# Key selection of two blocks moved to block 0's attention and merge, and the first block's table rows spread anew in a hybrid decoder layer

## The chip, the cores and the metric

One core of a Trainium2 chip runs the whole layer. The metric is the device time of one launch in microseconds (us), lower is better. The core has a matrix engine (TensorE, PE in the profile), a vector engine (VectorE, DVE), an activation engine (ScalarE, ACT), a general engine (GpSimd, POOL) whose queue here issues all the indirect gathers, and a queue of plain transfers (SyncE, SP).

## What is computed

512 tokens of width 1024, in blocks of 128, pass through one layer:

```
h      = rmsnorm(x) * (1 + scale1) + shift1            # shift, scale, gate from silu(c) @ w_ada
proj   = h @ w_in                                      # q f i g | q k v | index q, k, weights | gates a, b
ya     = hgrn2(q, f, i, g)                             # gated linear recurrence, 4 heads of 128
I      = sum_h w_h * relu(iq_h . ik)                   # index score of each causal key, 8 heads of 64
sel    = top_k(I, 128)                                 # per query
yb     = attention over sel (8 heads of 64, ALiBi)
x     += gate1 * ((sigmoid(ga) * (ya @ w_a) + sigmoid(gb) * (yb @ w_b)) @ w_out)
h2     = rmsnorm(x) * (1 + scale2) + shift2
# PEER: 8 heads, 16 experts of 16384 per token and head
scores = (h2 @ wq) . subkeys ; e = top16 of sums of two top16 lists ; g = softmax
x     += gate2 * sum_k g_k * gelu(h2 . u[e_k]) * v[e_k]
```

The first block of tokens has 128 causal keys at most, so it needs no selection. For blocks 1 to 3 the top 128 are found by 16 rounds, each of which finds the 8 largest and strikes them out.

## The kernel before

Five instruction streams are written out by hand, one for each engine, and meet at semaphores. PSUM is a ring of six banks for all products: `plan(key, engine)` gives every product ("fill") its number in one global order, with the engine that reads it, and TensorE writes fill k only when fill k-6 has been read. So all engines take the products in the order of the plan.

The stages, in the order of time:

1. The modulation, the projections `att_in`, `qf`, `ig`, the recurrence (fills `kl`, `intra`, `dS`, `o`), all four blocks together.
2. `yaT`, then `heads(0)`: attention of block 0, with the products of its branch gates (`FIRST_GATES`) between the heads. Then block 0's merge (`ya0`, `yb0`, `mT`, `out0`), its `h2`, its queries `q0` and its key scores `sc0`. Two of the five index projections (`idx_in`) stand between `out0` and `h2T`, three behind `sc0`. Packed weight pieces of 1 MB come to them through four small buffers (`w_small`, lanes).
3. Block 0's experts are gathered in **39 quarters**, run by `hook(q)` on TensorE, VectorE and ScalarE at places fixed by tables. Quarter q gathers four rows of `peer_u` (q < 32) and, from q = 6, four rows of `peer_v`, each row 512 KB over 128 partitions, from GpSimd's queue. VectorE does four dot products of u rows (`dots_quarter`, L1634), TensorE adds the v rows of seven quarters ago (`add_quarter`, L1161). Each quarter with q mod 4 = 1 from 5 to 25 holds `find0`, the choice of one head's 16 experts. The rows go through a ring of `RING0` slots in the order of `FIRST_ROWS`: a gather waits until the row `RING0` places ahead of it has been used (`slot_empty`).
4. Beside the quarters blocks 1, 2, 3 are worked off one by one: eight index scores (`I`), the selection in 16 rounds (L1721, L1722) with four quarters (`TOPK_HOOK`), then `heads(b)` with two (`HEAD_HOOK`). Four gate products (`BESIDE[b]`) go with each. Then the branches `ya_wa` and `yb_wb`, `out`, `h2`, and 16 queries with their scores (`qry`, `sc`), for blocks 1 to 3 together. Quarters 22 to 29 lie at branches and `out`, 30 to 38 behind the first nine queries.
5. Blocks 1 to 3: 24 heads of 16 rows. The first two heads have u and v apart: GpSimd gathers 32 u rows (the first eight each wait for the last user of its slot in block 0's ring), then 32 v rows, of which the ninth waits for the last query. After that come 352 double rows of 1 MB (`peer_uv`), L672. VectorE does the dot products (L1816), TensorE the sums (L1331).

The steps of stage 5 that matter below, in the GpSimd stream:

```
if n >= EARLY:
    pool.wait_ge(u_used, n - EARLY + 1)
else:
    kind, head, k = [r for m, r in enumerate(FIRST_ROWS) if m % RING0 == n + 2][-1]
    pool.wait_ge(v0_used, PK * head + k + 1)
```

## Time and profile before

| | us |
|---|---|
| median of 3 runs | 1921.47 (1915.85, 1921.47, 5205.11) |
| the profiled execution | 1920.7 |
| its span, first to last instruction | 1919.0 |

| engine | busy us | share of the span |
|---|---|---|
| TensorE, matmuls | 1511.0 | 79% |
| TensorE, weight loads | 741.2 | 39% |
| VectorE | 1277.1 | 67% |
| ScalarE | 425.3 | 22% |
| GpSimd | 765.0 | 40% |

637.19 MB move in the span, 536.91 MB of them on the queue of the indirect gathers. A share of busy time is a mean over stages that have different limits; the stretches between two points of time tell more. In a row of the stretches the clock column is the granted clock of TensorE as a share of 2.4 GHz, and the DMA column the mean busy share of 16 DMA engines.

### The profile page before, as it was taken

How to read it: one execution, taken by the hardware profiler on the slowest of the kernel's cores; microseconds unless marked ns; L12 is line 12 of the kernel's file. 1: busy time of each engine (PE TensorE's matmuls, PEld its weight loads, DVE VectorE, ACT ScalarE, POOL GpSimd, SP SyncE). 2: the span in 40 equal slices, each digit the busy share in tenths (PEclk: the TensorE clock that was granted, in tenths of full speed). 3: DMA queues.
4: the chain of work that ended last, by engine and by line, in shares of the span. 5: the costliest groups of instructions: out<-in, count | busy, mean ns of one | idle time of the engine just before them, and what ended most of it. 6: DMA issues, size and time to landing. Idle time of an engine off the chain costs nothing.

```text
span 1919.0 us, 15334 instructions
## 1 busy us (share of the span) xinstructions
PE 1511.0 (79%) x4716; PEld 741.2 (39%) x4716; DVE 1277.1 (67%) x3113; ACT 425.3 (22%) x1045; POOL 765.0 (40%) x721
## 2 busy tenths in 40 slices
PE   5999889994638469988969777777877768777777
PEld 2544644852314145754624322222322223323332
DVE  5556322678777965844585777777777778777754
ACT  2214422122112031021132222222222222222211
POOL 0000000354455635744575444444544444444541
PEclk8999989996767769989979999989999998999999
DMA  9842235786576857989899999999999999999995
GB/s 360 304 163 86 88 110 205 276 316 229 209 310 222 329 195 313 399 317 344 312 402 420 421 421 422 420 423 421 422 421 421 422 420 411 415 422 421 414 418 239
DMA packets 121908, 637.19 MB, mean 332 GB/s; under 512 B 15457, under 2 KB 15585, under 8 KB 72161
## 3 DMA queue, kind: packets, MB, share of 16 engines
q0 software_dynamic: 96768, 536.91, 69.6%
q1 hardware_dynamic: 25058, 99.29, 13.7%
q8 instruction: 38, 0.62, 0.1%
q14 instruction: 44, 0.36, 0.0%
HBM read 634.06 MB, written 2.10 MB: 332 GB/s over the span
## 4 chain that ended last, share of the span: by engine, by line
PE 41%; DMA 34%; DVE 15%; issue 4%; POOL 4%; ACT 2%; SPq 1%; DVEq 0%; ACTq 0%; POOLq 0%
PE PS L1040 21%; DMA WR<-in_peer_uv,idx_now 17%; PE PS L1331 12%; DMA MODS<-in_peer_uv,idx_now 9%; DMA FQ<-in_peer_uv,idx_now 4%; DVE WR L1816 2%; PE PS L1161 2%; PE PS L1295 2%; DMA WR<-in_peer_u,AI 2%; POOL WR L672 1%; PE PS L1046 1%; POOL WR L650 1%; DVE VG L1722 1%; DVE selw L1721 1%; POOL WR L636 1%
## 5 line engine op out<-in xcount | busy, mean ns | idle before, releaser
L1331 PE MATMUL PS<-WR,SM 128*128 128x512 f32 x1056 | 497.0, 620 | 147.5 <-ACT SM L993 147.5
L1816 DVE CUSTOM_DVE_ANT_0 WR<-WR,HT 128x1024 f32<-128x1024 f32 x264 | 321.3, 1225 | 164.7 <-DMA WR<-in_peer_uv,idx_now 133.7
L672 POOL DMA_INDIRECT WR<-in_peer_uv,idx_now x232 | 266.2, 1147 | 300.9 <-PE PS L1331 284.5
L1331 PEld LDWEIGHTS PS<-WR,SM 128*128 128x128 f32 x1056 | 200.0, 196 | 442.4 <-issue 236.4
L636 POOL DMA_INDIRECT WR<-in_peer_u,AI x128 | 143.6, 1122 | 205.7 <-DVE onorm L1601 122.3
L650 POOL DMA_INDIRECT WR<-in_peer_v,idx_now x128 | 136.7, 1068 | 180.7 <-PE PS L1161 147.0
L1016 ACT ACTIVATE aw<-aw 128x2 f32<-128x2 f32 x177 | 36.0, 203 | 689.3 <-DVE aw L1816 689.3
L1040 PE MATMUL PS<-HT,WR 128*128 128x384 f32 (+1 forms) x448 | 162.0, 520 | 0.1
L1331 PE MATMUL PS<-FQ,SM 128*128 128x512 f32 x240 | 115.2, 625 | 33.0 <-ACT SM L993 33.0
L993 ACT ACTIVATE SM<-ident,aw 128x128 f32<-128x128 f32 x384 | 130.0, 386 | 32.7 <-DVE aw L1822 19.6
L1040 PE MATMUL PS<-WR,HT 128*128 128x512 f32 (+1 forms) x320 | 128.7, 562 | 0.0
L1040 PEld LDWEIGHTS PS<-HT,WR 128*128 128x128 f32 x448 | 84.7, 191 | 78.4 <-issue 39.4
L672 POOL DMA_INDIRECT FQ<-in_peer_uv,idx_now x60 | 70.9, 1182 | 76.9 <-PE PS L1331 72.5
L1331 PE MATMUL PS<-XR,SM 128*128 128x512 f32 x120 | 67.6, 692 | 43.1 <-ACT SM L993 43.1
L1046 PE MATMUL PS<-ident,T 128*128 128x128 f32 x96 | 23.4, 358 | 98.9 <-ACT T L842 98.9
L1634 DVE CUSTOM_DVE_ANT_0 XR<-WR,MODS 128x1024 f32<-128x1024 f32 x64 | 78.4, 1225 | 30.1 <-DMA WR<-in_peer_u,AI 24.8
L1040 PE MATMUL PS<-FQ,WR 128*128 128x384 f32 x256 | 88.7, 502 | 0.7 <-ACT FQ L720 0.7
L1040 PEld LDWEIGHTS PS<-WR,HT 128*128 128x128 f32 x320 | 61.6, 194 | 63.1 <-issue 61.2
L1634 DVE CUSTOM_DVE_ANT_0 FQ<-WR,MODS 128x1024 f32<-128x1024 f32 x64 | 78.4, 1224 | 10.4 <-DMA WR<-in_peer_u,AI 10.0
L1816 DVE CUSTOM_DVE_ANT_0 FQ<-FQ,HT 128x1024 f32<-128x1024 f32 x60 | 72.5, 1224 | 18.9 <-DMA FQ<-in_peer_uv,idx_now 17.7
L1331 PEld LDWEIGHTS PS<-FQ,SM 128*128 128x128 f32 x240 | 45.5, 197 | 101.4 <-ACT SM L993 51.8
L606 POOL MEMSET SM<- 128x512 f32 x1 | 0.5, 524 | 194.0 <-PE PS L1046 194.0
(307 smaller groups left out, 2070.7 us busy)
## 6 DMA issues: line engine op xcount, KB each, us to landing
WR<-in_w_packed SPq DMA_DIRECT2D x30, 1024.0 KB, 7.6
WR<-in_w_in SPq DMA_DIRECT2D x4, 4096.0 KB, 13.8
XR<-in_w_ada SPq DMA_DIRECT2D x16, 1024.0 KB, 5.3
WR<-in_w_ada SPq DMA_DIRECT2D x4, 2048.0 KB, 13.2
WR<-in_w_out SPq DMA_DIRECT2D x1, 4096.0 KB, 13.1
WR<-in_peer_uv,idx_now POOLq DMA_INDIRECT x232, 18.6
WR<-in_w_in SPq DMA_DIRECT2D x1, 3072.0 KB, 12.6
WR<-in_peer_v,idx_now POOLq DMA_INDIRECT x160, 7.3
```

The source lines that it names most:

```text
L636: pool.indirect_dma_start(row0(number), None, peer_u[0], bass.IndirectOffsetOnAxis(ap=ei0[:, head * PK + k:head * PK + k + 1], axis=0))\
L650: pool.indirect_dma_start(row0(number), None, peer_v[0], bass.IndirectOffsetOnAxis(ap=now[:, g:g + 1], axis=0))\
L672: pool.indirect_dma_start(at, None, table[0], bass.IndirectOffsetOnAxis(ap=index, axis=0)).then_inc(arrived, 16)
L993: nc.scalar.activation(diag[:, k, :], ident[:, :], ACT.Copy, scale=aw[:, 2 * PK + k:2 * PK + k + 1]).then_inc(diag_ready, 1)
L1016: nc.scalar.activation(aw[:, PK + ks[0]:PK + ks[-1] + 1], aw[:, ks[0]:ks[-1] + 1], ACT.Gelu)\
L1040: ins = nc.tensor.matmul(ps[:, 0:n], lhsT, rhs, start=i == 0, stop=i == len(parts) - 1)
L1046: last = nc.tensor.transpose(ps[:, i * P:(i + 1) * P], a, ident[:, :])
L1161: last = nc.tensor.matmul(sums[q, h, :], spread[head % 2 if head != 6 else 2][:, 32 * g:32 * g + 32], row0(m)[:, 512 * h:512 * h + 512], s ...
L1295: last = nc.tensor.matmul(ps[:, 0:256], m1[:, k, (b - 1) * P:b * P], w[:, k, :], start=k == 0, stop=k == KD - 1)
L1331: last = nc.tensor.matmul(sums_of(head // PH)[:, h, :], diag[:, k, :], v[:, 512 * h:512 * h + 512], start=head % PH == 0 and k == 0, stop= ...
L1634: V.tensor_tensor_reduce(unread0[k % 2], row0(number), h2_0, 1.0, 0.0, ALU.mult, ALU.add, products0[head % 2][:, k:k + 1]).then_inc(u0_use ...
L1816: V.tensor_tensor_reduce(u, u, h2[:, head // PH, :], 1.0, 0.0, ALU.mult, ALU.add, products[:, k:k + 1]).then_inc(u_used, 1)
```

## The change

- `idx_in` (four products of 128x384 and one of 128x512 with eight steps each) moves from behind `out0` and `sc0` to stage 1, between `ig` and `kT`; its weights come as a tile of their own (`idx`) into the second big buffer.
- The index scores of block 1 are made beside `yaT`. Block 1's selection lies in `heads(0)`, two rounds a head. The scores of block 2 are made in `heads(0)` too, those of block 3 in `heads(2)`. Block 2's selection is split over block 0's merge (3, 8, 2 and 3 rounds).
- `w_small` has three lanes, then two, instead of four. `RING0` is 13. A dot product writes over its own row, so that the two scratch rows and a wait go.
- Four of the gate products move: two stand where `idx_in` 0 and 1 stood, six go with quarters 0 to 5 ahead of `heads(1)`, two in it, two behind it, four in block 3's selection.
- The 39 places: quarters 0-5 ahead of `heads(1)`, 6-7 in it, 8-9 behind it, 10-11 in `heads(2)`, 12-15 in block 3's selection, 16-18 in `heads(3)`, 19-22 at the branches, 23-26 at `out`, 27-35 behind queries 0, 1, 2, 3, 5, 7, 9, 11, 13, and 36-38 behind query 15. The routing of the next two heads lies between the dot products of quarters 27 to 32.

```diff
-    RING0 = 10
+    RING0 = 13
+    for j in range(5):
+        plan(("idx_in", j), "A")
     plan(("kT",), "A")
...
     for b in range(NB):
         plan(("yaT", b), "A")
+        for h in (2 * b, 2 * b + 1):
+            plan(("I", 1, h), "A")
...
-    TOPK_HOOK = {b: [4 + 6 * (b - 1) + n for n in range(4)] for b in LATER}
-    HEAD_HOOK = {b: {2: 8 + 6 * (b - 1), 5: 9 + 6 * (b - 1)} for b in LATER}
-    YA_HOOK, YB_HOOK = {3: 22, 7: 23}, {3: 24, 7: 25}
-    OUT_HOOK = [26, 27, 28, 29]
-    QUERY_HOOK = list(range(30, QUARTERS0 + ADD_LAG))
...
+    beside("first", "qgqgqgqgqgqg")
+    for h in (2, 5):
+        beside(("head", 1, h), "gq")
+    beside("between", "gqgq")
+    for h in (2, 5):
+        beside(("head", 2, h), "q")
+    for n in range(4):
+        beside(("select", n), "gq")
+    for h in (1, 4, 7):
+        beside(("head", 3, h), "q")
+    for j in (3, 7):
+        beside(("ya", j), "q")
+    for j in (3, 7):
+        beside(("yb", j), "q")
+    for n in range(4):
+        beside(("out", n), "q")
+    QUERY_QUARTERS = list(quarters_left)
+    for j in (0, 1, 2, 3, 5, 7, 9, 11, 13):
+        beside(("query", j), "q")
+    beside(("query", 15), "q" * len(quarters_left))
...
-        w_small = [WR[:, 0:2048], WR[:, 2048:4096], XR[:, 0:2048], FQ[:, 0:2048]]
+        w_small = [WR[:, 0:2048], WR[:, 2048:4096], FQ[:, 0:2048]]
...
         def row0(number):
-            at = 6144 + number % RING0 * D
-            return WR[:, at:at + D]
+            slot = number % RING0
+            if slot == RING0 - 1:
+                return XR[:, 3 * D:4 * D]
+            return WR[:, 4 * D + slot * D:5 * D + slot * D]
...
+                    if number == 10:
+                        pool.wait_ge(filled, fills[("sc0", 3)] + 1)
...
-                    kind, head, k = [r for m, r in enumerate(FIRST_ROWS) if m % RING0 == n + 2][-1]
+                    kind, head, k = [r for m, r in enumerate(FIRST_ROWS) if m % RING0 == n + 4][-1]
...
             def heads(b):
                 masked_scores(b, 0)
                 for h in range(AH):
                     if h + 1 < AH:
                         masked_scores(b, h + 1)
+                    if b == 0:
+                        select(1, 2 * h, 2 * h + 2)
+                    if b in INDEX_BESIDE:
+                        add_index(INDEX_BESIDE[b], h)
+                    beside(("head", b, h))
...
-                    if n >= 2:
-                        dve.wait_ge(u0_used, n - 1)
-                    V.tensor_tensor_reduce(unread0[k % 2], row0(number), h2_0, 1.0, 0.0,
+                    V.tensor_tensor_reduce(row0(number), row0(number), h2_0, 1.0, 0.0,
...
+            beside("first")
+            heads(1)
+            beside("between")
+            heads(2)
+            for n in range(4):
+                select(3, 4 * n, 4 * n + 4)
+                beside(("select", n))
+            heads(3)
...
+            ROUTE_BESIDE = {27: (0,), 28: (1,), 29: (2,), 30: (3, 4), 31: (5, 6), 32: (7,)}
+            for q in QUERY_QUARTERS:
+                hook(q)
+                for n in ROUTE_BESIDE.get(q, ()):
+                    if n % 4 == 0:
+                        fill_read(dve, ("sc", n // 2 + 1))
+                    route_part(n // 4, n % 4)
```

## Rows read from the trace of the kernel before

**Rows 1.** Busy time by stretch: us, busy of five engines, clock, DMA, GB/s

```profile
core 0: us, PE busy (x) PEld busy (x) DVE busy (x) ACT busy (x) POOL busy (x), PEclk, DMA share, GB/s
66.00:197.30 131.30, 131.30 (x328) 61.33 (x327) 74.13 (x65) 35.07 (x43) 0.00 (x0) 1.00 0.45 160
...
375.70:395.60 19.90, 19.84 (x60) 10.87 (x59) 18.86 (x33) 1.73 (x5) 15.31 (x12) 1.00 1.02 411
...
407.00:459.20 52.20, 27.43 (x96) 15.00 (x92) 49.36 (x137) 8.14 (x17) 21.14 (x17) 0.82 0.60 215
459.20:500.50 41.30, 21.19 (x96) 11.96 (x98) 29.50 (x90) 10.57 (x28) 20.65 (x22) 0.67 0.75 279
500.50:569.00 68.50, 39.01 (x152) 17.73 (x150) 55.68 (x138) 9.38 (x18) 35.89 (x33) 0.77 0.73 276
569.00:602.80 33.80, 29.15 (x120) 17.79 (x122) 21.41 (x52) 9.19 (x26) 16.07 (x15) 0.60 0.53 189
...
668.40:717.60 49.20, 31.03 (x143) 19.31 (x144) 33.82 (x91) 16.88 (x32) 17.34 (x19) 0.67 0.57 213
...
834.80:923.70 88.90, 81.92 (x363) 43.27 (x364) 33.70 (x106) 13.46 (x34) 37.99 (x41) 0.93 0.79 285
...
1003.00:1880.00 877.00, 678.42 (x1425) 271.70 (x1425) 640.15 (x1702) 193.39 (x575) 407.59 (x375) 0.96 1.01 420
```

**Rows 2.** GpSimd in order of time: start, us, line, [idle before <- releaser]

```profile
379.22 1.99 POOL L636 DMA_INDIRECT WR<-in_peer_u,AI  x1 [0.30 <-issue]
...
388.39 0.94 POOL L636 DMA_INDIRECT WR<-in_peer_u,AI  x1 [0.30 <-issue]
...
923.71 0.96 POOL L672 DMA_INDIRECT WR<-in_peer_u,idx_now  x1 [13.88 <-PE PS L1161]
```

**Rows 3.** TensorE in order of time: three index projections behind the scores

```profile
367.21 10.49 PE L1040 MATMUL PS<-HT,WR 128*128 128x384 f32 x32
377.54 7.03 PE L1040 MATMUL PS<-HT,XR 128*128 128x512 f32 x16
```

**Rows 4.** VectorE groups by shape, 400 to 720 us: count, busy us, mean ns

```profile
L1721 DVE MAX8 selw<-VG 128x8 f32<-128x384 f32 x16 | 9.0, 560 | 0.5
L1722 DVE MATCH_REPLACE8 VG<-selw,VG 128x384 f32<-128x384 f32 x16 | 8.7, 543 | 0.0
L1721 DVE MAX8 selw<-VG 128x8 f32<-128x256 f32 x16 | 6.8, 428 | 0.5
...
L1722 DVE MATCH_REPLACE8 VG<-selw,VG 128x256 f32<-128x256 f32 x16 | 6.5, 408 | 0.0
```

**Rows 5.** Stretches again: one choice of experts, block 3's scores, block 3's selection

```profile
429.38:440.72 11.34, 4.80 (x25) 1.83 (x24) 10.31 (x40) 0.59 (x2) 1.82 (x2) 1.00 0.70 264
611.20:668.40 57.20, 29.92 (x125) 12.62 (x123) 54.76 (x130) 5.74 (x10) 34.58 (x32) 0.83 0.81 295
602.80:611.20 8.40, 8.40 (x29) 3.99 (x28) 5.80 (x10) 4.67 (x8) 0.94 (x1) 0.89 0.61 243
```

**Rows 6.** TensorE in order of time: one query, its scores, one quarter's sums

```profile
907.12 5.43 PE L1040 MATMUL PS<-FQ,WR 128*128 128x384 f32 x16
912.38 0.83 PE L1318 MATMUL PS<-SM,T 128*128 128x128 f32 x6
913.15 1.92 PE L1161 MATMUL PS<-WR,VG 128*32 128x512 f32 x16
```

**Rows 7.** VectorE in order of time: two waits at block 0's merge

```profile
316.20 0.69 DVE L1673 TENSOR_TENSOR XR<-MODS,PS 128x512 f32<-128x512 f32 x1 [10.35 <-PE PS L1040]
...
351.08 0.29 DVE L1565 MAX8 FQ<-WR 128x8 f32<-128x128 f32 x1 [20.96 <-ACT WR L720]
```

**Rows 8.** SyncE's issue of a packed piece, in order of time

```profile
342.33 0.33 SPq L575 DMA_DIRECT2D WR<-in_w_packed  x1
```

**Rows 9.** DMA issues on the page: count, KB each, us to landing

```profile
WR<-in_w_packed SPq DMA_DIRECT2D x30, 1024.0 KB, 7.6
```

**Rows 10.** TensorE in block 2's heads: the same score product twice

```profile
571.82 1.65 PE L1040 MATMUL PS<-kT,AI 64*128 64x384 f32 x2
...
581.70 0.91 PE L1040 MATMUL PS<-kT,AI 64*128 64x384 f32 x2
```

More of the change, by code:

```diff
@@ L127, in plan_hook, with plan_beside @@
             plan(("turn", unit + 1), "A")
+    def plan_beside(place):
+        for kind, what in BESIDE.get(place, ()):
+            if kind == "gate":
+                plan(what, "A")
+            else:
+                plan_hook(what)
     def plan_heads(b):
@@ L911, in take_sc0 @@
             def take_sc0(i):
-                take(("sc0", i), sc0[:, 4 * i:4 * i + 4, :], quads)
+                take(("sc0", i), sc0[i], quads)
             take_q0(0)
@@ L1088, in _ @@
             token_major("ig", tile_loaded(pe, "ig"), hT, (512, 512))
+            tile_loaded(pe, "idx")
+            for j in range(4):
+                half = slice(j % 2 * P, j % 2 * P + P)
+                done(product(("idx_in", j), [(w_index[j // 2][:, k, half], hT[:, k, P:SEQ]) for k in range(KD)], TG))
+            done(product(("idx_in", 4), [(w_index[2][:, k, :], hT[:, k, :]) for k in range(KD)]))
             pe.wait_ge(q_ready, 1)
@@ L1175, in hook, with beside @@
                     turn(unit + 1)
+            def beside(place):
+                for kind, what in BESIDE.get(place, ()):
+                    if kind == "gate":
+                        beside_one(what)
+                    else:
+                        hook(what)
             def heads(b):
@@ L1185, in heads @@
                         att_out(b, h - 1)
-                    if b and h in HEAD_HOOK[b]:
-                        hook(HEAD_HOOK[b][h])
+                    if b in INDEX_BESIDE:
+                        index_scores(INDEX_BESIDE[b], h)
+                    beside(("head", b, h))
                     if b == 0 and h in FIRST_GATES:
@@ L1249, in _ @@
                 done(last)
[L1250 to L1253 removed]
             turn(0)
             turn(1, numbered[1])
[L1256 to L1269 removed]
+            beside("first")
+            heads(1)
+            beside("between")
+            heads(2)
+            for n in range(4):
+                beside(("select", n))
+            heads(3)
             def branch(name, weights_name, src, j, first):
@@ L1297, in _ @@
                     done(last)
-                hook(OUT_HOOK[n])
+                beside(("out", n))
             for b in LATER:
@@ L1550, in masked_scores, with beside @@
                 V.tensor_reduce(st[:, 16 + n:17 + n], z, AX.X, ALU.max, negate=True).then_inc(z_ready, 1)
+            def beside(place):
+                for kind, what in BESIDE.get(place, ()):
+                    if kind == "quarter":
+                        hook(what)
             def heads(b):
```

301 lines of the change are left out of this document (143 added, 158 removed).

## Prediction, made before the changed kernel ran

> **What bounds the kernel now.** I read the slices of the page first, then the stretches, then the engines in order of time. From 1003 to 1880 us the transfers run at a share of 1.01 and 420 GB/s [rows 1]: the double rows of blocks 1 to 3 are bound by the DMA engines, and nothing of the change touches their bytes. So the end is set by the moment at which that flow begins. That is 923.71 us, where GpSimd issues the first u row of the later blocks after waiting 13.88 us for TensorE's line 1161, the last sums of block 0 [rows 2]. From there to the end of the span it is 1919.0 - 923.7 = 995.3 us. The question is when block 0's last quarters are done.
>
> Ahead of that moment the limits change. From 66 to 197 us TensorE is busy in all 131.3 us [rows 1]. From 407 to 717.6 us VectorE leads: in the stretches 407-459, 459-500.5, 500.5-569, 569-602.8 and 668.4-717.6 it is busy 49.4 of 52.2, 29.5 of 41.3, 55.7 of 68.5, 21.4 of 33.8 and 33.8 of 49.2 us, with TensorE at a clock of 0.60 to 0.82 [rows 1]. What is missing there is the ping-pong of the heads and waits for rows. From 834.8 to 923.7 us, the queries, TensorE is busy 81.9 of 88.9 us, VectorE 33.7 [rows 1].
>
> **The change part by part.** I add up what each stretch up to the first gather of the later blocks gains or loses.
>
> *Stage 1.* Five index projections come between `ig` and `kT`, where TensorE has no gap. Two of 384 columns take 10.49 us, the one of 512 takes 7.03 [rows 3]; four and one are 28.0 us, and with the fill between them I take 28.5. Their weights are loaded under `ig`. All of it lies on the path: **+28.5**. Had TensorE had slack there it would be 0, but the stretch has none.
>
> *Beside `yaT` and in `heads(0)`.* Eight scores of block 1, with a relu and an add each, go ahead of the first masked scores. TensorE, ScalarE and VectorE hand them on with two buffers, about half a microsecond each: +3.5 (bounds 2 and 6). In `heads(0)` VectorE gets two rounds of 256 columns a head and one add; a round is 0.43 + 0.41 us and its small load [rows 4], so a head costs it under 4 us, beside a gate product of 7 us every second head. The index scores of block 2 put a product and a relu into each head's chain: +3 (0 to 8). Block 2's rounds cost 0.56 + 0.54 us and the load, 1.2 together [rows 4]; eight of them are 9.6 us in a wait of 10.35, the last three lie in a wait of 20.96 [rows 7]. If that cover were gone they would cost 9.6 and 5. I take 0. Together **+6.5**.
>
> *Three lanes instead of four.* Before, the fourth piece of block 0's query weights was issued when the index product had freed its lane; now it waits for `q0` 0, that is until about 342.3, where the fifth was issued before [rows 8]. It lands 7.6 us later [rows 9], while its half of `q0` 1 would start at about 345.7. So `sc0` 0, which VectorE waits for, comes **+4** later (0 to 8). The later pieces stall too, some 9 us in all, but only the tenth row's gather waits for `sc0` 3, and it is not due before.
>
> *Routing of heads 0 and 1* is as before.
>
> *Quarters before `heads(1)`.* Before, it was 83.5 us from the first dot product at 375.7 to 459.2: eight quarters, a wait for TensorE of 11.4 us, block 1's scores and its selection, one choice of experts. Now it is six quarters of four dot products, at the pace of the 16 that took 19.9 us [rows 1]: 24 x 1.24 = 29.8, one choice of 11.3 [rows 5], 0.5 for the weights: 41.6. So **-41.9**. GpSimd's issue of a row took 1.99 us beside dot products, 0.94 otherwise [rows 2], yet the 16 dot products kept their pace. By the Trainium skill, SBUF — State Buffer, section Who interferes with whom, a VectorE instruction with two SBUF inputs contends with a GpSimd instruction that reads SBUF; were each of the last 11 rows here issued at 2.29 us from start to start, the sum would be 11 us higher.
>
> *`heads(1)`.* 41.3 us before [rows 1], with a choice of experts of 11.3 that now comes behind it. A gate product (5.3 us) stands on TensorE ahead of either quarter; the dot products cover about 4.9 at full clock. At 1.2 GHz, half the clock, the uncovered part is up to 5.8 each. I take 2.5: **-8.8** (-11 to 0).
>
> *Behind `heads(1)`.* 68.5 us before for block 2's scores, selection and four quarters [rows 1]; now two quarters, a choice and a wait. The second quarter's rows need slots that the sums of the first one free, and these stand behind a gate product: about 7 us on TensorE and 8 to 12 until the rows are there, against 5.4 us of VectorE work. 5.4 + 9 of waiting + 4.9 + 11.3 = 30: **-38.5** (-48 if no row is late, -30).
>
> *`heads(2)`.* 33.8 us before [rows 1], now with eight products, relus and adds of block 3, 6 us of VectorE [rows 5]. Its waits take up a part: **+5** (0 to 12).
>
> *Block 3's selection* with four quarters and one choice is unchanged at 57.2, and the 8.4 us of its scores are gone from there [rows 5]: **-8.4**. *`heads(3)`* holds three quarters instead of two: **+4.9** (3 to 10).
>
> That brings the end of `heads(3)` from 717.6 to 717.6 + 28.5 + 6.5 + 4 - 41.9 - 8.8 - 38.5 + 5 - 8.4 + 4.9 = 668.9.
>
> *Branches, `out`, h2.* 834.8 - 717.6 = 117.2 us, TensorE-bound. Quarter 21, with a choice of experts, now stands in the middle of `yb_wb`, where `out` waits for VectorE's last add. VectorE is then 4.9 + 11.3 + 4.6 us behind its fourth product, TensorE only some 17: +4. Quarter 25, with a choice, stands ahead of the last quarter of `out`: 16.2 us on VectorE against 12.5 on TensorE, and the last adds behind: +6.5. Together **+10.5** (0 to 18).
>
> *The queries.* Before, the last sums were done at the ninth query, 88.9 us after the start, and the u rows of the later blocks were then gathered beside the other seven. Now quarters 36 to 38 stand behind query 15, and with 13 slots the first early gather waits for row 251, which quarter 37 uses. So all 16 queries come first: 16 x (5.33 + 0.67) = 96, eleven quarters of 1.86 [rows 6], two spreads of 1, 4 us of waits for rows where four quarters stand in a row: 122. **+33** (29 to 45). The routing that is now between the dot products was not on the path before (TensorE was), and gains nothing.
>
> *The end.* 995.3 us as before, less about **2** for packed pieces that no longer load beside the first gathers (0 to 5).
>
> Sum: -48.7 + 10.5 + 33 - 2 = -7.2 us. The profiled execution took 1920.7, 0.8 below the median of the runs shown; less 7.2 that is **1914 us**, which is the same within the 2% (38 us) that a measurement of this kernel can tell.
>
> **The rivals.**
>
> *The stages ahead of the queries run at VectorE's own pace.* If 13 slots take away every wait for rows and the products stay hidden, then from the first dot product to the end of `heads(3)` only VectorE's own work counts: 41.6 ahead of `heads(1)`; 20.7 in it (29.5 busy before [rows 1], less a choice, plus the weights and gaps); 21.7 behind it; 28.7 in `heads(2)` (21.4 plus 6 and gaps); 57.2; 41.6 in `heads(3)` (33.8 plus 4.9 and gaps). That is 211.5, against 668.9 - 414.7 = 254.2 in my sum: 43 us less, **1871**. For it: before, it waited for rows in half of the quarters, and there are 13 slots. Against it: in `heads(2)` VectorE was busy 21.4 of 33.8 us, and most of the rest was the ping-pong of four engines, which slots do not shorten [rows 1]. Chance 0.12.
>
> *TensorE stays slow between the quarters*, the slower side. A score product took 1.65 us, and 0.91 ten microseconds later [rows 10]; the granted clock of the stretch was 0.60 [rows 1]. If the clock is at 1.2 GHz all through `heads(1)`, the two quarters behind it and `heads(2)`, four gate products cost 5.3 us more each and the eight products of block 3 some 5: 26 us, **1940**. It decides if the gate products there take about 10.7 us. By the Trainium skill, TensorE: Matmul & The Clock Gate, section What's actually happening, the slow state is the default and activity releases it; the gate products bring activity, so this speaks for part of them only. Chance 0.14.
>
> *Rows come late at the queries.* If TensorE waits there and at `out` as VectorE did in some quarters before, an interval of 12 us for each of six crowded places instead of 8 to 10 gives +15: **1929**. For it: four quarters behind four queries. Against it: h2 gives GpSimd a head start. Chance 0.14.
>
> *The early gathers do not wait for the queries' end*, so that the 33 us are not lost: **1881**. The code orders it otherwise. Chance 0.03.
>
> **How the numbers follow.** My forecast of 1914 has a chance of 0.57. The bounds of the parts do not all fall one way; half of their sum is about 27 us either way, which gives 1887 to 1941 and takes in the slow clock and the late rows. Left out are the first rival and what lies beyond the bounds, 2 in 10. Faster than 1883: 0.13, slower than 1960: 0.07, within: 0.80.
>
> **What would show it.** Right: L1040 of the index projections at 197 to 226; block 0's first choice of experts at about 390; the end of `heads(3)` near 669; the queries from 797; the first L672 gather at about 919, released by L1161 behind the last query; 420 GB/s from there on. The prediction is wrong if the first L672 gather comes before 890 or after 945, or if its distance to the end is not within 5 us of 995.

## The result and the profile after

The changed kernel took **1931.31 us** (median of 5 runs, 1928.93 to 1936.52), the kernel before, run beside it, 1919.28 us: a ratio of **1.0064, 95% interval 1.0047 to 1.0081**. It is 12 us slower, where 1914 us was forecast. That lies within the 2% that the forecast called "the same" and within its range, but beyond its own uncertainty, and on the other side of the kernel before. (One run of the kernel before in this series took 5205.11 us and is left out of the ratio.)

The profiled execution after has a span of 1934.8 us, before 1919.0. First the stretches, cut at the boundaries of the forecast. They answer to [rows 1].

The view of busy time by stretch, of the changed kernel: us, busy time of TensorE, its weight loads, VectorE, ScalarE, GpSimd, TensorE's granted clock, the DMA engines' share, GB/s:

```profile
416.80:464.00 47.20, 35.84 (x102) 20.43 (x102) 39.50 (x90) 6.33 (x10) 33.45 (x28) 0.86 1.02 412
464.00:495.30 31.30, 27.57 (x111) 16.85 (x112) 19.10 (x52) 8.46 (x28) 9.27 (x8) 0.83 0.52 177
495.30:526.20 30.90, 17.59 (x70) 8.02 (x68) 20.40 (x58) 4.36 (x6) 23.18 (x22) 0.78 0.96 357
526.20:573.50 47.30, 44.53 (x136) 22.29 (x137) 27.18 (x61) 13.62 (x34) 17.22 (x16) 0.54 0.51 179
573.50:631.80 58.30, 35.69 (x135) 15.95 (x134) 54.91 (x131) 5.74 (x10) 35.01 (x31) 0.79 0.86 320
631.80:680.30 48.50, 33.56 (x160) 19.09 (x161) 38.89 (x103) 19.52 (x36) 19.89 (x21) 0.70 0.59 217
680.30:803.50 123.20, 109.20 (x491) 69.87 (x489) 88.06 (x206) 19.79 (x34) 74.91 (x70) 0.95 0.97 380
803.50:932.40 128.90, 123.98 (x546) 68.06 (x550) 49.10 (x135) 22.56 (x58) 61.38 (x63) 0.96 0.78 290
932.40:984.20 51.80, 0.78 (x8) 0.00 (x0) 34.78 (x57) 0.21 (x1) 42.07 (x34) 0.55 0.87 302
...
1025.90:1900.00 874.10, 670.30 (x1408) 267.30 (x1406) 642.24 (x1702) 189.59 (x571) 405.26 (x371) 0.96 1.01 421
```

From the top: the six quarters ahead of `heads(1)`; `heads(1)`; the two quarters behind it; `heads(2)`; block 3's selection; `heads(3)`; branches, `out` and h2; the queries up to the first u row of the later blocks; the 32 early u rows; the flow of double rows. Three rows stand out. The first has the DMA engines full (1.02, 412 GB/s), with VectorE busy 39.50 of 47.20 us. `heads(2)` has TensorE busy in 44.53 of 47.30 us at a clock of 0.54, where before it was 29.15 of 33.80 [rows 1]. And while the early u rows come, TensorE does nothing (0.78 us in 51.80), because all queries are over.

GpSimd in order of time, of the changed kernel, from the first early u row over the first v row to the first double row (start, us, line, idle before and its releaser). The first answers to the last line of [rows 2]:

```profile
932.35 0.96 POOL L706 DMA_INDIRECT WR<-in_peer_u,idx_now  x1 [7.51 <-PE PS L1212]
...
984.19 1.78 POOL L706 DMA_INDIRECT WR<-in_peer_v,idx_now  x1 [0.31 <-issue]
...
1025.85 0.96 POOL L706 DMA_INDIRECT FQ<-in_peer_uv,idx_now  x1 [0.27 <-POOL idx_now L701]
```

The kernel before has these three at 923.71, 968.40 and 1010.26 us. So the change is 8.6 us late at the first, and loses 7.1 more while the 32 rows are issued. Behind that nothing changes: from the first double row to the end of the span it is 908.7 us before and 908.95 after (1934.8 - 1025.85). The table sets this one profiled execution, with 1936.5 us the longest of the five, against the forecast; its misses add up to 22.8 us.

| stretch | forecast | measured | miss |
|---|---|---|---|
| block 0's first choice of experts begins | 390.1 | 392.2 | +2.1 |
| two choices of experts (as before) | 24.6 | 24.6 | 0 |
| six quarters | 41.6 | 47.2 | +5.6 |
| `heads(1)` | 32.5 | 31.3 | -1.2 |
| behind it | 30 | 30.9 | +0.9 |
| `heads(2)` | 38.8 | 47.3 | **+8.5** |
| block 3's selection | 57.2 | 58.3 | +1.1 |
| `heads(3)` | 54.1 | 48.5 | -5.6 |
| branches, `out`, h2 | 127.7 | 123.2 | -4.5 |
| queries to the first early row | 122 | 128.8 | **+6.8** |
| from there to the end of the span | 993.3 | 1002.4 | **+9.1** |

One profile carries some chance in each row. In six profiles of kernels that are the same up to the end of `heads(3)` (the changed kernel twice, e1_dense, e2_denser, e5_onein and e11_psum, all below) that end lies between 675.9 and 683.5 us; the forecast had 668.9. In the repeat of the changed kernel (e6_again) the large misses are +6.2 in the six quarters, +6.3 in `heads(2)`, +6.1 in the queries and +3.4 at the end, against -5.6 in `heads(3)`.

### The profile page after: what moved, and what is told of

It reads as the page before. It is cut to its first block, busy times and chain, and to the rows that moved or that the text cites. A ratio compares the mean times of both kernels' runs of the same rounds, so it can differ in the third digit from the quotient of the medians.

```text
span 1934.8 us, 15220 instructions
## 1 busy us (share of the span) xinstructions
PE 1522.7 (79%) x4716; PEld 741.0 (38%) x4716; DVE 1277.6 (66%) x3113; ACT 422.3 (22%) x1043; POOL 774.4 (40%) x721
## 3 DMA queue, kind: packets, MB, share of 16 engines
q1 hardware_dynamic: 25058, 99.29, 13.5%
## 4 chain that ended last, share of the span: by engine, by line
PE 43%; DMA 31%; DVE 16%; POOL 4%; issue 3%; ACT 2%; SPq 1%; DVEq 0%; ACTq 0%; POOLq 0%
PE PS L1082 23%; DMA WR<-in_peer_uv,idx_now 15%; PE PS L1375 13%; DMA MODS<-in_peer_uv,idx_now 10%; DMA FQ<-in_peer_uv,idx_now 3%; PE PS L1212 2%; DVE WR L1875 2%; POOL WR L706 2%; DVE WR L1715 2%; POOL WR L669 2%; DMA WR<-in_peer_u,AI 2%; PE PS L1340 1%; PE PS L1088 1%; DMA XR<-in_x 1%; DVE FQ L1875 1%
## 5 line engine op out<-in xcount | busy, mean ns | idle before, releaser
L669 POOL DMA_INDIRECT WR<-in_peer_u,AI x119 | 133.8, 1124 | 252.4 <-DVE onorm L1684 136.4
L1082 PE MATMUL PS<-HT,WR 128*128 128x384 f32 (+1 forms) x464 | 176.0, 540 | 0.5 <-DMA WR<-in_w_packed 0.5
L684 POOL DMA_INDIRECT WR<-in_peer_v,idx_now x118 | 127.2, 1078 | 98.0 <-PE PS L1212 31.8
L1715 DVE CUSTOM_DVE_ANT_0 WR<-WR,MODS 128x1024 f32<-128x1024 f32 x119 | 140.7, 1223 | 17.1 <-DMA WR<-in_peer_u,AI 16.2
L1375 PE MATMUL PS<-FQ,SM 128*128 128x512 f32 x240 | 110.1, 602 | 25.6 <-ACT SM L1035 25.6
L1082 PEld LDWEIGHTS PS<-HT,WR 128*128 128x128 f32 x464 | 91.7, 200 | 83.3 <-issue 46.3
L1082 PEld LDWEIGHTS PS<-FQ,WR 128*128 128x128 f32 x256 | 49.0, 196 | 40.2 <-issue 10.5
```

The lines of the kernel that those rows point to most:

```text
L669: pool.indirect_dma_start(row0(number), None, peer_u[0], bass.IndirectOffsetOnAxis(ap=ei0[:, head * PK + k:head * PK + k + 1], axis=0))\
L684: pool.indirect_dma_start(row0(number), None, peer_v[0], bass.IndirectOffsetOnAxis(ap=now[:, g:g + 1], axis=0))\
L1082: ins = nc.tensor.matmul(ps[:, 0:n], lhsT, rhs, start=i == 0, stop=i == len(parts) - 1)
L1375: last = nc.tensor.matmul(sums_of(head // PH)[:, h, :], diag[:, k, :], v[:, 512 * h:512 * h + 512], start=head % PH == 0 and k == 0, stop= ...
L1715: V.tensor_tensor_reduce(row0(number), row0(number), h2_0, 1.0, 0.0, ALU.mult, ALU.add, products0[head % 2][:, k:k + 1]).then_inc(u0_used, 1)
```

## Experiments

All ratios are to the kernel before, run on the same chip in the same series. Where two kernels are compared in microseconds of device time, the difference is taken from their ratios.

### Where the last quarters stand

The first of two kernels (e1_dense) spreads the last quarters densely over the queries:

```diff
-    for j in (0, 1, 2, 3, 5, 7, 9, 11, 13):
-        beside(("query", j), "q")
-    beside(("query", 15), "q" * len(quarters_left))
+    for j in range(12):
+        beside(("query", j), "q")
```

> The changed kernel with quarters 27 to 38 behind queries 0 to 11, one each, instead of behind 0, 1, 2, 3, 5, 7, 9, 11, 13 and three behind 15. Theory A (what sets the start of the flow is the query behind which quarter 37 stands, and the five queries behind it can run beside the early gathers): the first early gather comes five queries of 6 us sooner, less up to 9 us of new waits for rows: at 901 to 911 instead of 932.35, and the time is 1900 to 1910 us, 9 to 19 us under the kernel before. Theory B (the v rows come no faster, one quarter every 10 us, so that TensorE waits for them wherever the quarters stand): first early gather at 922 or later, time 1921 or more. Theory C (early gathers run slower when no query stands beside them, 1.62 us each against 1.40): with queries beside them they take 44 to 47 us again instead of 51.8; if the pace has another cause they take 50 to 53.

Measured: 1916.86 us, ratio 0.9993 (0.9982 to 1.0004), some 14 us under the changed kernel and level with the kernel before. GpSimd in order of time, of this kernel:

```profile
910.03 0.96 POOL L705 DMA_INDIRECT WR<-in_peer_u,idx_now  x1 [12.77 <-PE PS L1211]
917.28 0.94 POOL L705 DMA_INDIRECT WR<-in_peer_u,idx_now  x1 [6.28 <-PE PS L1211]
```

The first early row came where theory A put it, 22 us sooner. But the second row waits for a slot that quarter 38 frees, one query later: 6.28 us, where 0.30 is usual. I had counted quarter 37 alone. Without that wait the 32 rows took 50.8 - 6.0 = 44.8 us with queries beside them, as theory C had it. The time missed the expected 1900 to 1910, between A and B.

The second (e2_denser) puts two quarters behind a query, where no u rows are left to gather:

```diff
+    for j in range(9):
+        beside(("query", j), "q" if j < 5 else "qq" if j < 8 else "q")
```

> As the run before, but quarters 32 to 37, which gather no u rows any more, stand two behind each of the queries 5, 6 and 7, and quarter 38 behind query 8, so quarter 37 is done at the eighth query. Theory A: first early gather three queries sooner than with one quarter a query, 883 to 893, time 1880 to 1892. Theory B in a weaker form (two v quarters need 16 slots and 10 us of GpSimd's issue, more than 13 slots and a query with two quarters, 9.7 us, give): TensorE waits 5 to 8 us for rows behind each of the three queries, the first early gather stays within 8 us of that run, and so does the time.

Measured: 1906.01 us, ratio 0.9929 (0.9910 to 0.9947), where theory A had 1880 to 1892. The first early row is at 903.52, 98.3 us behind the first query (805.23), where the changed kernel needs 128.8; TensorE waits 13.6 us for v rows in six places. So theory A decides the sign and rows start to bind, as theory B in its weaker form said: not three queries were won over the run before, but one (6.5 us at the first early row, inside B's 8). The time fell by 12 us between the two, more than B allowed; the profiles, 1905.7 against 1911.0 us, do not show where the rest was won.

### What the scores of block 3 cost in heads(2)

The third kernel (e3_i3):

```diff
-    INDEX_BESIDE = {0: 2, 2: 3}
+    INDEX_BESIDE = {0: 2}
...
     plan_heads(2)
+    for h in range(IH):
+        plan(("I", 3, h), "A")
```

(with the same eight scores ahead of `select(3, ...)` on the three engines)

> The changed kernel with the index scores of block 3 taken out of heads(2) and put ahead of block 3's selection, as they were before the change. Theory D (the 47.3 us of heads(2), 8.5 over the forecast, are the chain of TensorE, ScalarE's relu and VectorE's add that the scores put into each head): heads(2) falls to 34 to 37 us, the scores cost 8.4 us by themselves, the end of heads(3) comes 2 to 5 us sooner than 680.3, and the time is 1926 to 1930. Theory E (heads(2) is long because its two quarters wait for rows): it stays at 43 or more, the scores come on top, and the time is 1935 or more.

Measured: 1922.56 us, ratio 1.0017 (1.0002 to 1.0032), 9 us under the changed kernel, more than expected. Stretches of this kernel: `heads(2)` and block 3's scores:

```profile
524.30:554.70 30.40, 25.26 (x120) 15.47 (x122) 21.06 (x51) 9.18 (x26) 13.31 (x12) 0.72 0.63 218
554.70:563.50 8.80, 8.80 (x28) 4.05 (x27) 5.79 (x9) 4.56 (x8) 3.75 (x4) 0.82 1.01 403
```

`heads(2)` fell by 16.9 us, and the scores by themselves cost 8.8. Theory D holds. Why they cost twice as much inside is in VectorE's waits (line, releaser: us, times, longest). In `heads(2)` of the changed kernel, where L1624 and L1626 add up the scores and L871 is their relu:

```profile
DVE VG L1626 <- ACT VG L871: 15.6, 7, 3.4
DVE VG L1624 <- ACT VG L871: 3.3, 1, 3.3
DVE VG L1591 <- PE PS L1082: 0.2, 1, 0.2
```

and of this kernel, without the scores:

```profile
DVE SM L1578 <- PE PS L1086: 4.9, 4, 2.5
DVE VG L1597 <- PE PS L1086: 4.0, 3, 2.3
```

VectorE is busy 27.18 instead of 21.06 us, 6.1 more, just what the scores were priced at. But it waits 19.1 us instead of 8.9, 10.2 more. Together that is 16.3 of the 16.9 us. Each add waits for ScalarE's relu, which waits for TensorE's product, and that stands between two heads, in TensorE's order of time, of the changed kernel:

```profile
528.17 0.90 PE L1088 MATMUL PS<-ident,T 128*128 128x128 f32 x3 [15.29 <-ACT T L895]
529.00 2.07 PE L1082 MATMUL PS<-AI 64*128 64x512 f32 x2
530.87 1.48 PE L1082 MATMUL PS<-kT,AI 64*128 64x384 f32 x2
```

An index score (second line) takes 2.07 us at the granted clock of 0.50, that is 1.2 GHz, that this stretch had from 526 to 556 us; TensorE had been idle for 15.29 us ahead of it. The eight are 16.2 us of TensorE's time. It is tempting to put the whole 16.9 down to them and to the clock, but the repeat of the changed kernel has the same stretch at a clock of 0.65 (the last 0.9 us of the row belong to the selection behind it):

```profile
526.00:572.00 46.00, 40.23 (x137) 20.33 (x138) 27.99 (x62) 13.36 (x34) 17.70 (x16) 0.65 0.56 192
```

There some products are shorter, two of them 1.12 us, TensorE stands idle more, and the stretch is hardly shorter. Over all eight profiles with the scores inside, `heads(2)` takes 45.1 to 47.3 us at granted clocks of 0.54 to 0.69, and 46.1 at the highest of them; the kernel before, without the scores there, has 33.8 us at 0.60 and about the same at 0.70. So the clock is worth 2 us or so here. The rest are the waits of a longer chain; no run took them apart further, with another order of the products, say.

### What 13 slots are worth

The fourth (e4_ring10):

```diff
-    RING0 = 13
+    RING0 = 10
```

> The changed kernel with 10 slots for block 0's rows instead of 13. Theory F (13 slots take waits for rows away where quarters stand close: in the first six, behind heads(1), beside the selection and in the queries): two quarters' rows no longer fit ahead of the one in work, so each of some 15 close quarters waits 1 to 2 us more, and the time is 1940 to 1960. Theory G (VectorE and the order of the places set the pace, and slots only let rows arrive earlier than they are used): the time stays within 4 us of 1931.

Measured: 1956.15 us, ratio 1.0196 (1.0176 to 1.0215), 25 us over the changed kernel. Theory F. Place by place: the six first quarters took 46.6 us (416.4 to 463.0), no more than with 13 slots. The places behind them pay: with the same start, `heads(2)` begins 6.7 us late, `heads(3)` 9.6, the queries 10, the first early row 21.9 (954.20). Waits of VectorE behind `heads(1)`, of this kernel (line, releaser: us, times, longest):

```profile
DVE WR L1715 <- DMA WR<-in_peer_u,AI: 14.1, 5, 9.4
```

The changed kernel has 5.7 us in three waits from the start of `heads(1)` on to the same end. So the slots do what the forecast granted them, but not in the first quarters, where theory F had expected them to pay too.

### Why the early rows took 51.8 us

GpSimd issues these rows without a pause, so the issue itself must be long. GpSimd and, below, VectorE in order of time, of the changed kernel:

```profile
937.34 1.37 POOL L706 DMA_INDIRECT WR<-in_peer_u,idx_now  x1 [0.30 <-issue]
939.02 1.91 POOL L706 DMA_INDIRECT WR<-in_peer_u,idx_now  x1 [0.30 <-issue]
941.23 1.16 POOL L706 DMA_INDIRECT WR<-in_peer_u,idx_now  x1 [0.30 <-issue]
942.70 1.85 POOL L706 DMA_INDIRECT WR<-in_peer_u,idx_now  x1 [0.30 <-issue]
```

```profile
936.67 1.23 DVE L1875 CUSTOM_DVE_ANT_0 WR<-WR,HT 128x1024 f32<-128x1024 f32 x1 [54.05 <-DMA WR<-in_peer_u,idx_now]
...
938.89 1.23 DVE L1875 CUSTOM_DVE_ANT_0 WR<-WR,HT 128x1024 f32<-128x1024 f32 x1 [0.98 <-DMA WR<-in_peer_u,idx_now]
...
940.36 1.23 DVE L1875 CUSTOM_DVE_ANT_0 WR<-WR,HT 128x1024 f32<-128x1024 f32 x1 [0.23 <-DMA WR<-in_peer_u,idx_now]
...
942.51 1.23 DVE L1875 CUSTOM_DVE_ANT_0 WR<-WR,HT 128x1024 f32<-128x1024 f32 x1 [0.92 <-DMA WR<-in_peer_u,idx_now]
```

The dot product that starts at 938.89 ends at 940.12, 1.10 us after the issue of 939.02 began, and that issue takes 1.91. The other three: 0.56 and 1.37, 0.36 and 1.16, 1.04 and 1.85. Each issue lasts as long as the dot product in flight has left, and 0.81 us more. An issue with nothing in flight takes 0.94, and so does one that meets the last 0.13 us of a product. All 32 early issues of the changed kernel and of the kernel before fit this within 0.04 us. Three edits and two repeats belong to this. The first (e5_onein) takes the two-input product away from the early rows; what it computes in its place is not the product that the layer needs.

> The changed kernel with the 32 dot products of the early gathers replaced by a copy of one column and a scale-and-add over the other 1023 columns, which read one SBUF operand instead of two (the first two heads' products of blocks 1 to 3 are therefore not those of the reference). Theory H (a gather's issue waits on GpSimd until the dot product in flight has ended and then needs 0.81 us; the trace of the changed kernel has 1.37, 1.91, 1.85, 1.60 us where the dot ends 0.56, 1.10, 1.04, 0.79 us after the issue's start): no issue of the 32 takes over 1.0 us, they take 40 to 42 us from the first u to the first v gather instead of 51.8, and the time is 1920 to 1926 us. Theory I (any VectorE instruction over a row of 1024 columns holds GpSimd up, or the rate is that of the landing rows): issues of 1.2 us and more remain, 45 us or more, time 1927 to 1932.

```diff
-                    dot(head, k, row(n % EARLY), products)
+                    u = row(n % EARLY)
+                    V.tensor_copy(products[:, k:k + 1], u[:, 0:1])
+                    V.tensor_scalar(u[:, 1:D], u[:, 1:D], 1.0, 0.5, ALU.mult, ALU.add).then_inc(u_used, 1)
```

Measured: no issue over 1.04 us, 41.5 us for the 32 rows, and 1927.45 us, ratio 1.0044 (1.0028 to 1.0060): the rows as theory H had them (it had said 1.0 us and 40 to 42), the time at I's edge, since 1920 to 1926 had been worked out from the one long profile of 51.8. It does not prove that the count of operands matters. One issue of it, and the instruction in flight:

```profile
943.86 1.04 POOL L706 DMA_INDIRECT WR<-in_peer_u,idx_now  x1 [0.30 <-issue]
```

```profile
943.40 0.68 DVE L1922 TENSOR_SCALAR WR<-WR 128x1023 f32<-128x1023 f32 x1
```

It ends 0.22 us into the issue, which takes 1.04: again 0.81 and a little more. A scale-and-add of 0.68 us for 1023 columns, near twice the pace of the product, holds the issue too; it is only shorter. So a replacement of the same length was needed (e9_reduce), this time for block 0's products too; it leaves out the multiplication by h2.

> The changed kernel with all 128 dot products of block 0 and the 32 of the early gathers replaced by a sum over the row, one instruction that reads one SBUF operand (the routed experts' products are therefore not those of the reference). In e5_onein the replacement was also shorter (0.85 us against 1.23), here it should take 1.1 us, so the occupied time of VectorE stays. Theory H (GpSimd's issue waits for a two-input instruction in flight to end): no issue takes over 1.1 us anywhere; the six first quarters fall from 47.2 to 41 to 43 us, since the issues of 1.99 us beside the first dot products are gone; the 32 early gathers take 40 to 42 us; the time is 1912 to 1924. Rival N (any long VectorE instruction holds the issue, and only the short one of e5_onein did not): issues of 1.3 to 1.9 us remain, and the time is 1926 to 1932.

```diff
-                    V.tensor_tensor_reduce(row0(number), row0(number), h2_0, 1.0, 0.0,
-                                           ALU.mult, ALU.add, products0[head % 2][:, k:k + 1]).then_inc(u0_used, 1)
+                    V.tensor_reduce(products0[head % 2][:, k:k + 1], row0(number), AX.X, ALU.add).then_inc(u0_used, 1)
```

Measured: 1921.12 us, ratio 1.0010 (0.9996 to 1.0025). VectorE and GpSimd by group while the early rows come, of this kernel (count, busy us, mean ns, idle before):

```profile
L1919 DVE TENSOR_REDUCE aw<-WR 128x1 f32<-128x1024 f32 x27 | 32.9, 1220 | 58.2 <-DMA WR<-in_peer_u,idx_now 56.9
```

```profile
L706 POOL DMA_INDIRECT WR<-in_peer_u,idx_now x32 | 30.1, 940 | 16.9 <-PE PS L1212 7.8 <-issue 6.4 <-DVE aw L1919 2.4
```

An instruction of 1.22 us, as long as the product's 1.23, and every issue is at 0.94 us; the changed kernel has a mean of 1.285. The 32 rows took 40.0 us. This agrees with the Trainium skill, SBUF — State Buffer, section Who interferes with whom: a VectorE instruction with two SBUF inputs contends with a GpSimd instruction that reads SBUF, one with a single input outside the faster modes does not. The sum also writes one column where the product wrote 1024; the next kernel writes all of them again. What I had expected of block 0's first quarters fell, though: they took 46.2 us with issues of 0.94 us, not 41 to 43. The stretch of this kernel:

```profile
417.40:463.60 46.20, 34.34 (x102) 19.37 (x101) 39.16 (x67) 6.33 (x10) 25.56 (x29) 0.91 1.02 412
```

The DMA engines are at 1.02 and 412 GB/s with and without the long issues. Six gate products' weights of 1 MB for every two share them with the rows. The long issues cost nothing to speak of there: over all kernels with this order the stretch takes 46.1 to 47.8 us. That the transfers are the limit is read from their share; no run took bytes away from this stretch.

The operand can be moved instead of the product. In the next kernel (e11_psum) block 1's h2 is copied to PSUM once the queries are done:

```diff
+            h2_psum = PS[:, 4:6, :].rearrange("p a b -> p (a b)")
+            dve.wait_ge(act_read, read_by_then(len(reader) - 1, "A"))
+            step(V.tensor_copy(h2_psum, h2[:, 0, :]))
...
-                    dot(head, k, row(n % EARLY), products)
+                    u = row(n % EARLY)
+                    V.tensor_tensor_reduce(u, u, h2_psum, 1.0, 0.0,
+                                           ALU.mult, ALU.add, products[:, k:k + 1]).then_inc(u_used, 1)
```

> The changed kernel, in which VectorE copies block 1's h2 into two PSUM banks once the queries are done, and the 32 dot products of the early gathers read it from there: the same product and the same output, with one SBUF operand instead of two. If theory H holds by the number of SBUF operands, as e9_reduce had it (32 issues of 0.94 us, 40.0 us), no issue takes over 1.1 us, the early gathers take 40 to 42 us instead of 45 to 52, and the time falls by 4 to 9 us, to 1922 to 1928. If a two-operand instruction holds the issue whatever its second operand, issues of 1.3 to 1.9 us remain, and the time is 1930 to 1933. If the PSUM operand makes the product longer than the 1.24 us of an issue, the products set the pace and the early gathers take 32 times that.

Measured: 1925.46 us, ratio 1.0038 (1.0023 to 1.0053), some 5 us under the changed kernel by ratios whose intervals just touch (1.0047 to 1.0081 there), the rows in 40.0 us. The same two groups of this kernel:

```profile
L1924 DVE CUSTOM_DVE_ANT_0 WR<-WR,PS 128x1024 f32<-128x1024 f32 x27 | 33.0, 1221 | 10.6 <-DMA WR<-in_peer_u,idx_now 9.5
```

```profile
L706 POOL DMA_INDIRECT WR<-in_peer_u,idx_now x32 | 30.0, 939 | 16.9 <-PE PS L1212 7.8 <-issue 6.1 <-DVE aw L1924 2.7
```

The product has the same length from PSUM and writes the same row, and no issue waits. A little is given back behind it: the v rows take 43.2 us instead of 41.7.

Whether the 51.8 us belong to the change was asked of the two kernels themselves, run again unaltered (e6_again, e10_before).

> The changed kernel once more, unaltered, to see how much of the tail's 9 us over the forecast belongs to the change. Theory J (the length of the early gathers is a matter of phase between dot products and issues that falls out anew in each execution: 44.7, 51.8, 50.8, 53.0, 46.2 and 47.4 us in the six profiles so far, with and without queries beside them): another length between 45 and 53 us, and a span lower or higher by that much. Theory K (it belongs to this kernel): 51 to 53 us again and a span of 1933 to 1937.

Measured: 1931.78 us, ratio 1.0067 (1.0048 to 1.0087), span 1926.5 us. Its 32 rows took 45.9 us.

> The kernel before once more, unaltered, to see how its own early gathers vary. Theory J (phase, anew in each execution): 43 to 50 us instead of 44.7, with the span following it. Theory K (this kernel keeps a good phase since its queries stand beside): 44 to 45 us again.

Measured: 1918.45 us, ratio 1.0005 (0.9990 to 1.0020), span 1911.5 us; its rows took 43.3 us from a first row at 916.50. GpSimd by group, of the changed kernel again and of the kernel before again:

```profile
L706 POOL DMA_INDIRECT WR<-in_peer_u,idx_now x32 | 35.6, 1113 | 16.9 <-issue 8.8 <-PE PS L1212 7.8 <-POOL idx_now L701 0.3
```

```profile
L672 POOL DMA_INDIRECT WR<-in_peer_u,idx_now x32 | 33.1, 1033 | 23.3 <-PE PS L1161 13.9 <-issue 9.1 <-POOL idx_now L667 0.3
```

The same program gives 51.8 and 45.9 us: theory J. For the kernel before, 44.7 and 43.3 hardly tell it from theory K. With a product in flight nearly always, what an issue costs is the point at which it meets it. Queries beside the rows may still matter a little. Less their waits for slots the rows took 43.3 to 47.0 us in the six profiles with queries beside them (the kernel before twice, e1_dense, e2_denser, and e7_both and e8_branches below), and 45.9 to 51.8 in the four without (the changed kernel twice, e3_i3, e4_ring10). Whether that is the queries or chance can't be said from so few.

Nor do these rows make all of the scatter. The two profiles of the kernel before differ by 7.5 us (1919.0 and 1911.5), and 7.2 of that is there already at the first early row (923.71 and 916.50).

### Putting the gains together

The seventh kernel (e7_both) has the edits of the second and the third; the eighth (e8_branches) also has ten quarters in the branches and `out` instead of eight:

```diff
-    for j in (3, 7):
+    for j in (1, 4, 7):
         beside(("ya", j), "q")
-    for j in (3, 7):
+    for j in (1, 4, 7):
         beside(("yb", j), "q")
...
+    for j in range(7):
+        beside(("query", j), "q" if j < 4 else "qq")
...
-            ROUTE_BESIDE = {27: (0,), 28: (1,), 29: (2,), 30: (3, 4), 31: (5, 6), 32: (7,)}
+            ROUTE_BESIDE = {29: (0, 1), 30: (2,), 31: (3, 4), 32: (5, 6), 33: (7,)}
```

> The quarters 32 to 37 two behind each of queries 5 to 7 (as in e2_denser) and the index scores of block 3 ahead of its selection (as in e3_i3) in one kernel. If the two gains add (-25 and -9 us against the changed kernel, since one lies ahead of the queries and the other in them): 1896 to 1900 us. If the earlier end of heads(3) is eaten by rows that come no sooner: 1903 to 1907.

> As e7_both, with ten instead of eight quarters in the branches and out (behind products 1, 4 and 7 of both branches), so that the queries begin with quarter 29: quarters 29 to 32 behind queries 0 to 3, 33 to 38 two behind each of 4, 5 and 6. Theory L (in e2_denser the queries ran at the pace of the rows, 98 us for eight queries that need 71 of TensorE, while GpSimd had 10 us of idle in the stage ahead of them): two quarters of rows move into the stage ahead, which grows by 4 to 8 us, and the queries up to the first early gather shrink by 14 to 20: 6 to 16 us under e7_both, 1884 to 1892 us. Rival M (the stage ahead is bound by VectorE and rows too, so it grows by what the queries lose): within 4 us of e7_both.

Measured: **1894.84 us**, ratio 0.9873 (0.9850 to 0.9895), and **1885.55 us**, ratio 0.9826 (0.9799 to 0.9852), the fastest, some 33 us under the kernel before. The two gains add, to a little more than the 1896 to 1900 expected; the third is 9 us. Stretches of the eighth kernel, branches to h2 and the queries to the first early row:

```profile
670.20:799.60 129.40, 112.52 (x518) 70.38 (x516) 98.08 (x224) 21.36 (x37) 92.24 (x85) 0.94 1.01 401
799.60:885.06 85.46, 73.89 (x330) 36.59 (x334) 38.20 (x116) 11.98 (x29) 44.32 (x47) 0.90 0.91 345
```

The stage ahead grew from 123.2 (the seventh's as well as the changed kernel's) to 129.4 us and now has the DMA engines at 1.01 (0.97 in the changed kernel). The queries to the first early row shrank to 85.5 from 98.4 us in the seventh, by 12.9 where 14 was the least expected. Theory L in direction and time.

The last kernel (e12_all) gives the eighth four PSUM banks instead of six for TensorE's results, and puts h2 in the two that come free, for block 0's dot products and the early ones.

> e8_branches with four PSUM banks instead of six for TensorE's turn of results; the two that come free hold block 0's h2, then block 1's, and all 128 dot products of block 0 and the 32 of the early gathers read it from there. If the products no longer hold up the issues, the six first quarters shrink by 4 to 6 us and the places behind them by as much again, and 2 to 4 us come from the early gathers (42 us net of waits in e8_branches): 1872 to 1880 against 1885.6. Rival: four banks make TensorE wait for ScalarE and VectorE in stage 1, the heads and the branches; 100 of the fills at 0.2 us are 20 us, and the time is 1885 or more.

Measured: 1892.41 us, ratio 0.9871 (0.9849 to 0.9893), some 9 us slower than without, where 1872 to 1880 was expected. No early row's issue is over 0.97 us, but the first dot product of block 0 is at 424.20 instead of 415.57 us, and the 8.6 us are there to the end (first early row 893.61 instead of 885.06). Waits of TensorE up to there, of this kernel, the largest of those that grew:

```profile
PE PS L1085 <- DVE SM L1578: 5.9, 3, 2.0
```

The eighth has 2.3 us there. TensorE's waits up to that point are 5.9 us longer in all; the rest, and how much of it is the copy of h2 to PSUM, is not taken apart. The rival's direction was right and its size half as large. The 32 early rows took 40.1 us less their waits, against 44.1 in the eighth. And its six first quarters took 46.3 us against 46.2: once more the long issues had cost nothing there.

## Why the prediction was wrong

The forecast had the right end of the chain and the wrong sign: 7 us faster, where the change is 12 us slower. Two steps had their mechanism wrong, the cost of the scores in `heads(2)` and the limit of the first quarters. Two terms were too small, the queries and the tail. Too high a price for `heads(3)` and the branches, 10.1 us, hid a part of this in the sum; that was luck.

**The bound.** Right: the double rows run at 421 GB/s as before, and from their first to the end it is 908 to 910 us in every kernel here. The end follows the early rows one for one.

**Stage 1 and the merge.** Right to 2.1 us. TensorE, in order of time, of the changed kernel; four index products and the one of 512 columns:

```profile
196.59 27.67 PE L1082 MATMUL PS<-HT,WR 128*128 128x384 f32 x80
```

27.67 us against the 28.5 taken. That the lanes cost 4 us was not tried by itself.

**Quarters before `heads(1)`: 47.2, not 41.6.** The step said "Now it is six quarters of four dot products, at the pace of the 16 that took 19.9 us". That row already had DMA at 1.02 and 411 GB/s [rows 1], which I read as VectorE's pace, and the step put waits for rows at nothing. VectorE's waits in this stretch, of the changed kernel:

```profile
DVE WR L1715 <- DMA WR<-in_peer_u,AI: 6.2, 5, 1.6
```

At 412 GB/s the 47.2 us carried some 19.4 MB, 41.6 us would carry 17.1: an estimate, but it says the same as the wait. The sentence on issues of 2.29 us, which the sum did not use, named 11 us; issues of such a length exist here, but they do not set the pace in this place (46.2 us, with 5.4 of waiting, without any long issue).

**`heads(1)` and behind it.** 31.3 and 30.9, forecast 32.5 and 30. The rival of a slow TensorE is refused there: the gate products took 5.38 to 6.78 us, not 10.7.

**`heads(2)`: +5 was forecast, +13.5 came** (33.8 us before, 47.3 now), and +16.9 against the same kernel without the scores (30.4). This is the step that failed by its mechanism. It priced the scores as 6 us of VectorE, and "Its waits take up a part". VectorE's 6 us came true, but its waits took up nothing: they grew by 10.2 us, because every add waits for a relu that waits for a product. The rival of a slow TensorE had the low clock right in this one stretch (0.54), but not its price: at 0.69 the stretch is as long. The 8.4 us that left the selection were bought with 16.9.

**`heads(3)`, branches, `out`.** 48.5 and 123.2 us, 5.6 and 4.5 less than forecast. In `heads(3)` VectorE is busy 38.89 us instead of 33.82 [rows 1], and the stretch is no longer than before: the third quarter fills its waits. For the branches and `out`, +6.0 instead of +10.5, no run shows which part was priced too high.

**The queries: 128.8, not 122.** All 16 came first, as the text said. The wait for rows was 4.73 us, about the 4 taken. Behind it the clock was lower: that quarter's sums took 3.64 us instead of 1.92 and the next query 6.39 instead of 5.43, and the first two queries took 12.85 us instead of 10.7. These make 4.9 of the 6.8 us. But the larger fault is one of design that the sum priced without weighing: **+33** for the last quarters behind query 15, more than any other positive term. The dense kernels took 14 and 26 us of it back, which made the change level with the kernel before and 0.7% faster.

**"The end: 995.3 us as before, less about 2".** Measured 1002.4 and, in the repeat, 996.7 (1926.5 - 929.76). The step failed in taking the 32 early rows as a constant. Their length depends on how issues meet dot products. The profile of before had it in its own issue times between 0.93 and 1.79 us. So a profile's span carries several us of chance in this place, and of the 9.1 us of miss 5.7 were gone when the same kernel ran again. With no product to meet (e9_reduce, e11_psum) the same distance is 991.9 and 991.5 us.

Of the rivals, "VectorE's own pace" (1871) is out: VectorE waited 6.2 us for rows in the first quarters and 19.1 us for the other engines in `heads(2)`. "Rows late at the queries" (+15) is out too: the one wait for rows was 4.73 us, as taken, and most of the +6.8 found there are products at a lower clock. The case that came true was none of them: waits in `heads(2)` that grew, full DMA engines in the first quarters, slower queries, and a tail that is longer, in part by chance. The forecast also gives two ranges, 1887 to 1941 from the bounds of its parts and 1883 to 1960 with its chances, and no step from one to the other.

## What to carry to other kernels

Work moved into a chain that passes from engine to engine is not hidden by the waits in that chain; here it made them longer. Ask what each new step will wait for, and not only how long the engine that takes it is busy: 6 us of VectorE's work cost 16.9. Where many small pieces of a long job are spread over later work, put them as densely as the arriving rows allow, because what waits for the last of them can then run beside the rest; here that was worth 26 us, three times the moved scores. And when GpSimd issues gathers back to back beside VectorE products, put one of the product's two operands in PSUM if banks are idle: some 5 us for one copy, but a loss where the banks had to be taken from TensorE. Before reading a difference of a few us between two profiles, profile one of the kernels again: here the same program differed by 8 us.

## What the hardware showed that I had not expected

- A gather's issue on GpSimd waits for the two-input VectorE product in flight to end and then takes 0.81 us: 0.94 us with nothing or no more than 0.13 us in flight, up to 1.99. A product that starts while the issue runs does not hold it, and the products keep their 1.23 us.
- A one-input sum of 1.22 us and the product with its second operand in PSUM (1.22 us) leave every issue at 0.93 to 0.97 us. A scale-and-add at near double pace (0.68 us) holds it.
- This makes the same rows of one program vary: 51.8 and 45.9 us in two profiles of the changed kernel, 6.0 of the 8.3 us by which their spans differ (1934.8 and 1926.5). In the kernel before (1919.0 and 1911.5) it is 1.4 of 7.5 us; what made the rest, ahead of the rows, was not looked for.
- In a chain of short products between four engines the granted clock of TensorE decided little: `heads(2)` with the scores took 47.3 us at 0.54, 45.1 at 0.65 and 46.1 at 0.69.
